# A hybrid decoder step on eight cores: order of the first transfers, warming products, transfer size in the FFN, and the strips of one state product

## The chip, the cores and the metric

The kernel runs on the 8 cores of one Trainium2 chip, in one launch. Each core computes its own tokens with all of the weights; the cores exchange nothing. The metric is the device time in microseconds of the slowest core.

## The reference, cut to what matters

One layer of a decoder, for a prompt of 256 tokens and 8 samples of 8 new tokens with 256 cached ones. Everything is float32.

```
h = rmsnorm(x);  z = h @ w_in            # 2048 x 11288: GLA q k v r, gate inputs, FoX q k v, two branch gates
o_gla = gated linear attention(q, k, v, log_a, state)     # 4 heads, dk 128, dv 256
o_fox = forgetting attention(q, k, v, log_f, paged cache) # 8 heads, 128
x = x + (sigmoid(gate_a)*(o_gla' @ w_pa) + sigmoid(gate_b)*(o_fox @ w_pb)) @ w_o
x = x + (silu(h2 @ w_gate) * (h2 @ w_up)) @ w_down        # h2 = rmsnorm(x), d_ff 5632
return rmsnorm(x), new keys, values, log_f, GLA states
```

## The kernel before, in words

**Work of a core.** A core owns 40 tokens (`MINE`: 8 sample tokens, 32 prompt tokens). Keys of all 264 tokens (`T`) are computed on every core, since its queries need them; values never are as such: the probabilities are multiplied with x first (`y`), and then with the weights.

**The stream of weights.** All large weights pass once through TensorE in 488 units of 128 x 1024 float32 (512 KB). The function `plan` writes the order of the units out by hand: kinds `key` (two units for each of 12 heads, 8 products of 128 x 264 in a unit), `block` (projections, 4 products on 40 columns in a unit), `gv` and `fv` (values of GLA and FoX), `down` (the down projection). The FFN (`J_FFN` onward) begins with unit 224. The units lie in a ring `weights_raw` of `RAW` = 16 slots, 8 MB. The SP queue loads two units (1 MB, 8 KB in each partition) with a transfer (`load`, L400) and waits before it until `units_done` says that TensorE has finished the two units 16 places earlier. Every slot pair has one semaphore `landed`.

**The order on each engine** is a loop over units u. In each round TensorE runs `multiply(u)`, and then side work that is due at fixed unit numbers: `AT_NARROW` (16 products with the narrow weights), `AT_SUM` (the sum of squares of x), `AT_JOIN`, `AT_ZA`, `AT_TOK` (transposes of x), `AT_QK`, `AT_Y` and `AT_Y_FOX` (products with x before the values), `AT_LOGITS`, `AT_FOX`. From `AT_JOIN` to `AT_EXPS` these numbers hang on each other. VectorE, ScalarE and GpSimd run the matching steps of the same loop.

**The start.** SP issues x in four pieces `xT` of 528 KB (4 of 16 feature tiles each), `narrow_w`, then the units in pairs. The plan begins with both halves of key tile 0, then both of key tile 1. ScalarE (L646) and VectorE (L946) scale each piece of x as it lands and square it. ScalarE's queue issues `rules` (544 KB) and `resid` (416 KB) between pieces (L649, L650). TensorE begins with `WARM` = 5 products of ones, which compute nothing that is used.

**The state product.** In the eight units `("gv", 0, i)` TensorE also multiplies `y[:, :, GH * OWN:MIX]`, 64 columns (`ZDK`), with the value weights of one head, in bank `MORE`, for the prompt's end state: one product of 64 columns for each of two feature tiles, the one on output rows 0 to 63, the other on 64 to 127, which VectorE adds later (`state_end`).

**The end.** The final norm, and y is stored in two halves by SP and ScalarE.

Of the kernel before, what the change touches and what calls it, by code (L numbers as in the profile page):

```python
# [14 lines left out]
P = 128  # L15
# [6 lines left out]
GH, DK, DV = 4, 128, 256  # L22
# [32 lines left out]


RAW = 16
PAIRS = RAW // 2
HALF = P // 2
PAIR = HALF + MINE  # L60
WIDE = BLOCK // 2
# [13 lines left out]
GROUPS = 2  # L75
ZDK = DK // 2
MIX = GH * OWN + ZDK
WARM = 5


def parts_of(job):
# [3 lines left out]
def plan():  # L85

    own = iter([("block", j, i) for j in range(J_PB) for i in range(parts_of(j))])
    units = [("key", n, i) for n in range(2) for i in range(2)]

    def blocks(n):  # L90
        units.extend(next(own) for _ in range(n))

    def key(n):
        units.extend(("key", n, i) for i in range(2))

    def values(kind, n):
# [12 lines left out]
    for n, after in zip(range(5, KEYS), (8, 6, 8, 6, 8, 8, 0)):  # L109
        key(n)  # L110
        blocks(after)
    left = list(own)
    units += left[:-8]
    for g in range(GROUPS):
        values("fv", g)
    units += left[-8:]
    for j in range(J_PB, J_FFN):
        units += [("block", j, i) for i in range(parts_of(j))]
    for b in range(FB):
        units += [("block", J_FFN + 2 * b + g, i) for g in range(2) for i in range(8)]  # L120
# [10 lines left out]
JOB_END = [PLAN.index(("block", j, parts_of(j) - 1)) for j in range(JOBS)]  # L131
DOWN_END = [PLAN.index(("down", FB - 1, 2 * m + 1)) for m in range(NBLOCK)]
AFTER = 8
UPS = range(J_FFN + 1, JOBS, 2)
TURNED = [*range(J_GATE_A), *range(J_PB, J_FFN), *UPS]

# [26 lines left out]
    return "block_taken", J_FFN - J_PA + b + 1  # L163


AT_NARROW = 0
AT_SUM = 1
AT_JOIN = 3
AT_ZA = AT_JOIN + 2
AT_FOX_SUMS = AT_ZA + 6  # L170
AT_TOK = AT_ZA + 8
# [46 lines left out]


def hybrid_step(nc, xT, x_tokens, page_rows, row_in_page, cache_kT, cache_v, cache_lf, state_gla, g_final, gains_in, rules_in, a2_in, w_narrow,  # L220
                w_key, w_gq, w_gla, w_fox, w_gates, w_pa, w_pb, w_out, w_gate_up, w_down, y_out, kT, v_prompt, v_sample, lfT, state_s, state_p):
    def source(u):
        kind, n, i = PLAN[u]
        if kind == "down":
            return w_down[(8 * n + i) // 2]
        if kind == "key":
            return w_key[(2 * n + i) // 2] if n < GH else w_fox[(2 * (n - GH) + i) // 2]
        if kind == "gv":
            return w_gla[(8 * n + i) // 2]
        if kind == "fv":  # L230
            return w_fox[(2 * FH + 8 * n + i) // 2]
        if n < J_FQ:
            return w_gq[(i) // 2]
        if n < J_R:
            return w_fox[(2 * FH + 16 + 8 * (n - J_FQ) + i) // 2]
        if n < J_GATE_A:
            return w_gla[(16 + 8 * (n - J_R) + i) // 2]
        if n < J_PA:
            return w_gates[(8 * (n - J_GATE_A) + i) // 2]
        if n < J_PB:  # L240
            return w_pa[(4 * (n - J_PA) + i) // 2]
        if n < J_OUT:
            return w_pb[(4 * (n - J_PB) + i) // 2]
        if n < J_FFN:
            return w_out[(8 * (n - J_OUT) + i) // 2]
        return w_gate_up[(8 * (n - J_FFN) + i) // 2]

    with ExitStack() as ctx:
        def sb(name, shape, dt=F32):
# [140 lines left out]
        landed = [ctx.enter_context(nc.semaphore(f"weights_landed_{s}")) for s in range(PAIRS)]  # L390

        block = ctx.enter_context(nc.Block())

        @block.sync
        def _(sp):
            def load(u):

                if u >= RAW:
                    sp.wait_ge(on["units_done"], u - RAW + 2)
                sp.dma_start(raw[:, u % RAW:u % RAW + 2, :].rearrange("p a b -> p (a b)"), source(u)).then_inc(landed[u % RAW // 2], 16)  # L400

            for c in range(4):
                sp.dma_start(x_raw[:, 4 * c:4 * c + 4, :], xT[:, 4 * c:4 * c + 4, :]).then_inc(on[f"x_landed_{c}"], 16)  # L403
            sp.dma_start(narrow_w, w_narrow).then_inc(on["narrow_landed"], 16)  # L404
            for u in range(0, UNITS, 2):
                load(u)
            sp.wait_ge(on["y_ready_first"], 1)
            sp.dma_start(y_out[:, 0:2, :], final[:, 0:2, :]).then_inc(on["y_stored"], 16)
            sp.wait_ge(on["y_stored"], 32)

        @block.gpsimd
        def _(pool):
# [39 lines left out]
            pool.dma_start(lfT, lf_rows[:, 0:MINE]).then_inc(on["lf_stored"], 16)  # L452
            pool.wait_ge(on["gv_read"], 1)
            pool.dma_start(state_p, state_end[:, :]).then_inc(on["state_prompt_stored"], 16)
            pool.wait_ge(on["states_read"], 2)
            pool.dma_start(state_s, states).then_inc(on["state_sample_stored"], 16)
            for g in range(GROUPS):
# [17 lines left out]
        def _(act):  # L475
# [187 lines left out]
        def _(dve):  # L663
# [307 lines left out]
        def _(pe):  # L971
# [25 lines left out]

            def multiply(u):
                kind, n, i = PLAN[u]
                pe.wait_ge(landed[u % RAW // 2], 16 * (u // RAW + 1))  # L1000

                def weights(at, columns):
                    return raw[:, u % RAW, at:at + columns]
# [20 lines left out]
                elif kind == "gv":  # L1024
# [272 lines left out]
def _paired(name, w):  # L1297

    if not name.startswith("w_") or name == "w_narrow" or w.shape[2] != WIDTH:
        return w  # L1300
    return w.reshape(-1, 2, P, WIDTH).transpose(0, 2, 1, 3).reshape(-1, P, 2 * WIDTH)


def _by_halves(x):
# [44 lines left out]
def _lay_out(inputs):  # L1349
# [16 lines left out]
        "w_fox": join(_tiles(w_in, [FK + DH * h for h in range(FH)]) + _blocks(w_in, [FV, FV + BLOCK], False) + _blocks(w_in, [FQ, FQ + BLOCK])),  # L1366
        "w_gates": join(_blocks(w_in, [GATE_A + c for c in whole] + [GATE_B + c for c in whole])),
        "w_pb": join(_blocks(a["w_pb"][0], whole)),
        "w_out": join(_blocks(a["w_o"][0], whole)),
        "w_gate_up": join([t for pair in zip(gate, up) for t in pair]),  # L1370
        "w_down": down.reshape(8 * FB, P, WIDTH),
    }
    shared = {n: np.ascontiguousarray(_paired(n, v)) for n, v in shared.items()}
    turns = []
    for core in range(CORES):

# [10 lines left out]
        for j in range(4):  # L1387
# [4 lines left out]
        turns.append({  # L1392
            "gains": gains,
            "a2": join([a["w_gla_a2"][0][:, thin], a["b_gla_a"][:, thin]]),
            "w_key": join(_tiles(w_in[:, GK + thin], [DK * h for h in range(GH)])),
            "w_gq": join(_blocks(w_in[:, GQ + thin], [0])),
            "w_gla": turns[-1]["w_gla"] if core % 2 else join(_blocks(w_in[:, GV + wide], [0, BLOCK], False) + _blocks(w_in[:, GR + wide], [0, BLOCK])),
            "w_pa": turns[-1]["w_pa"] if core % 2 else join(_blocks(a["w_pa"][0][wide, :], whole)),
        })
        turns[-1] = {n: np.ascontiguousarray(_paired(n, v)) for n, v in turns[-1].items()}  # L1400
    maps, positions = [], []
    for core in range(CORES):
        position, rules = _rules(core)
# [4 lines left out]
        if core % 2:  # L1408
# [10 lines left out]


ORDER = ("xT", "x_tokens", "page_rows", "row_in_page", "cache_kT", "cache_v", "cache_lf", "state_gla", "g_final", "gains", "rules", "a2", "w_narrow",
         "w_key", "w_gq", "w_gla", "w_fox", "w_gates", "w_pa", "w_pb", "w_out", "w_gate_up", "w_down")
# [42 lines left out]
```

## Time and profile before

| | us |
|---|---|
| three timed runs | 808.69, 810.4, 862.44 |
| their median | 810.4 |
| the profiled execution, its own time | 805.38 |
| its span, slowest core (core 5) | 803.4 |
| spans of the eight cores | 800.5, 795.8, 801.6, 802.8, 798.8, 803.4, 800.8, 802.5 |
| PE busy in the span | 612.6 |
| DVE, ACT, POOL busy | 88.8, 59.4, 15.3 |

The profile is of one execution on core 5; the trace holds all cores. PE is the matmul side of TensorE, PEld its weight load. Engines other than TensorE are busy for a ninth of the span or less, and the 16 DMA engines of the core are busy in nearly every slice.

### The profile page before, as it was taken

What the parts mean: (1) busy time and instruction counts of PE and PEld (TensorE: products, weight loads), DVE (VectorE), ACT (ScalarE), POOL (GpSimd) and SP (SyncE); (2) the same over time, 40 slices, a digit from 0 to 9 for tenths busy, and PEclk for the clock granted to TensorE, in tenths of its full rate; (3) what the DMA queues carried; (4) which work ended last, traced back from release to release, by engine and by line L of the source; (5) the groups of instructions that cost most, each with busy time, mean ns of one, the idle gap of its engine ahead of it and who ended that gap; (6) DMA issues with size and microseconds to landing.
All of it is one profiled execution on the core that took longest, in us unless ns stands there. A gap on an engine that the chain in (4) does not pass through costs nothing.

```text
span 803.4 us, 10740 instructions; the slowest of 8 cores (795.8 to 803.4 us)
## 1 busy us (share of the span) xinstructions
PE 612.6 (76%) x4940; PEld 342.0 (43%) x4940; DVE 88.8 (11%) x202; ACT 59.4 (7%) x141; POOL 15.3 (2%) x29
## 2 busy tenths in 40 slices
PE   3999999999999999766566665666666666666564
PEld 2756765576766655332232322332232323222232
DVE  4151131212212201100000000000000000000002
ACT  4040010100001100000100000000000000000001
POOL 3200000000000000000000000000000000000000
PEclk7999999999999999999999999999999999999998
DMA  8999999999999999999999999999999999999993
GB/s 262 342 339 344 334 337 306 322 333 341 347 330 345 334 305 326 342 339 346 325 342 346 343 330 334 338 349 344 321 343 345 348 340 326 344 345 343 332 345 110
DMA packets 37883, 264.44 MB, mean 329 GB/s; under 512 B 4558, under 2 KB 4558, under 8 KB 6607
## 3 DMA queue, kind: packets, MB, share of 16 engines
q1 hardware_dynamic: 35973, 258.51, 95.2%
q0 software_dynamic: 1344, 4.01, 1.5%
q10 hardware_dynamic: 522, 1.25, 0.5%
q8 instruction: 39, 0.64, 0.3%
q14 instruction: 5, 0.04, 0.0%
HBM read 262.40 MB, written 1.34 MB: 328 GB/s over the span
## 4 chain that ended last, share of the span: by engine, by line
DMA 56%; PE 43%; SPq 0%; issue 0%; DVE 0%; ACT 0%; DVEq 0%
PE banks L973 42%; DMA weights_raw<-in_w_gate_up 31%; DMA weights_raw<-in_w_down 17%; DMA weights_raw<-in_w_out 5%; DMA weights_raw<-in_w_key 2%; PE banks L976 1%; SPq L403 0%; ACT y L636 0%; DVE y L770 0%; ACT y L628 0%; SPq L404 0%; DVE resid L925 0%; ACT rms L490 0%; ACT rms L491 0%; DVE rms L933 0%
## 5 line engine op out<-in xcount | busy, mean ns | idle before, releaser
L973 PE MATMUL banks<-weights_raw,area 128*40 128x256 f32 x2368 | 288.2, 386 | 167.7 <-DMA weights_raw<-in_w_gate_up 100.7
L973 PEld LDWEIGHTS banks<-weights_raw,area 128*40 128x40 f32 x2368 | 134.5, 117 | 316.9 <-DMA weights_raw<-in_w_gate_up 141.3
L973 PE MATMUL banks<-weights_raw,x_in 128*40 128x256 f32 (+2 forms) x1024 | 131.1, 425 | 0.9 <-DVE y L770 0.9
L973 PE MATMUL banks<-x_in,weights_raw 128*128 128x264 f32 x384 | 92.9, 402 | 11.5 <-DMA weights_raw<-in_w_key 11.5
L973 PEld LDWEIGHTS banks<-x_in,weights_raw 128*128 128x128 f32 x384 | 75.0, 198 | 28.5 <-DMA weights_raw<-in_w_key 12.2
L973 PEld LDWEIGHTS banks<-weights_raw,x_in 128*40 128x40 f32 (+2 forms) x1024 | 55.4, 115 | 43.0 <-issue 10.8
L875 DVE SCALAR_TENSOR_TENSOR y<-banks,rms,y 104x256 f32<-104x256 f32 x11 | 5.3, 484 | 377.2 <-PE banks L973 377.2
L973 PE MATMUL banks<-weights_raw,y 128*32 128x128 f32 (+2 forms) x416 | 30.0, 317 | 0.0
L973 PEld LDWEIGHTS banks<-weights_raw,y 128*32 128x32 f32 (+1 forms) x416 | 16.5, 112 | 19.4 <-issue 15.4
L605 ACT ACTIVATE y<-banks,rms 104x256 f32<-104x256 f32 x11 | 5.2, 476 | 206.9 <-PE banks L973 206.9
L973 PE MATMUL banks<-weights_raw,fox_in 128*40 128x256 f32 x128 | 14.8, 381 | 2.6 <-DMA weights_raw<-in_w_pb 2.6
L973 PE MATMUL banks<-weights_raw,gla_in 128*40 128x256 f32 x128 | 16.0, 384 | 0.0
L973 PE MATMUL banks<-probs_t,x_tok 128*128 128x256 f32 x64 | 16.0, 392 | 0.0
L619 ACT ACTIVATE area<-banks 128x160 f32<-128x160 f32 x11 | 3.4, 305 | 168.6 <-PE banks L976 168.6
L882 DVE RECIPROCAL gates<-exps 104x256 f32<-104x256 f32 x8 | 14.0, 1753 | 0.3
L973 PEld LDWEIGHTS banks<-probs_t,x_tok 128*128 128x128 f32 x64 | 11.5, 189 | 4.5 <-issue 3.2
L973 PE MATMUL banks<-mix,x_tok 128*128 128x192 f32 x64 | 12.5, 339 | 0.0
L973 PEld LDWEIGHTS banks<-mix,x_tok 128*128 128x128 f32 x64 | 10.2, 189 | 3.2 <-issue 3.2
L973 PEld LDWEIGHTS banks<-weights_raw,fox_in 128*40 128x40 f32 x128 | 7.6, 117 | 8.8 <-DMA weights_raw<-in_w_pb 3.5
L973 PEld LDWEIGHTS banks<-weights_raw,gla_in 128*40 128x40 f32 x128 | 7.0, 116 | 6.9 <-issue 2.9
L591 ACT ACTIVATE exps<-banks,rstd_tok 104x256 f32<-104x256 f32 x8 | 3.8, 476 | 76.0 <-PE banks L973 76.0
L770 DVE COPY y<-banks 128x384 f32<-128x384 f32 (+1 forms) x8 | 5.0, 625 | 34.6 <-PE banks L973 34.6
(217 smaller groups left out, 205.5 us busy)
## 6 DMA issues: line engine op xcount, KB each, us to landing
weights_raw<-in_w_gate_up SPq DMA_DIRECT2D x88, 1024.0 KB, 22.8
weights_raw<-in_w_down SPq DMA_DIRECT2D x44, 1024.0 KB, 22.9
weights_raw<-in_w_gates SPq DMA_DIRECT2D x32, 1024.0 KB, 14.2
weights_raw<-in_w_fox SPq DMA_DIRECT2D x24, 1024.0 KB, 16.2
weights_raw<-in_w_gla SPq DMA_DIRECT2D x16, 1024.0 KB, 17.2
weights_raw<-in_w_out SPq DMA_DIRECT2D x16, 1024.0 KB, 22.4
weights_raw<-in_w_pa SPq DMA_DIRECT2D x8, 1024.0 KB, 14.7
weights_raw<-in_w_pb SPq DMA_DIRECT2D x8, 1024.0 KB, 11.1
```

The lines of the kernel that those rows point to most:

```text
L591: act.activation(exps[0:PAIR, j % 2, :], result, ACT.Exp, scale=rstd_tok[0:PAIR, 5:6]).then_inc(on["block_copied"], 1)
L605: act.activation(silu_g[:, 0, :], result, ACT.Silu, scale=rms[:, 0, 1:2]).then_inc(on["block_copied"], 1)
L619: act.activation(hidden[b % 2][:, :, :], turned(), ACT.Copy).then_inc(on["turned_copied"], 1)
L770: dve.tensor_copy(y[:, 2 * b:2 * b + 2, 0:width], bank3(5 + b % 2, 0, 2, width)).then_inc(on["y_ready_dve"], 1)
L875: dve.scalar_tensor_tensor(out=hidden_tok[:, b % 2, :], in0=result, scalar=rms[:, 0, 1:2], in1=silu_g[:, 0, :], op0=ALU.mult, op1=ALU.mult ...
L882: dve.reciprocal(gates[:, j - J_GATE_A, :], e).then_inc(on["gate_ready"], 1)
L973: return pe.matmul(out, lhsT, rhs, start=start, stop=stop, skip_group_check=True)
L976: return pe.transpose(out, in_, ident[0:rows, 0:rows])
```

## The change

1. `units` begins with the first half of key tiles 0 and 1, then the second half of both. SP issues a piece of x and a single unit (512 KB) in turn, four times, then `narrow_w`, then `rules` (which left ScalarE's queue), then the pairs.
2. `WARM` goes from 5 to 9; `AT_NARROW` from 0 to 3, `AT_SUM` from 1 to 4, `AT_JOIN` from 3 to 7, and what hangs on them (`AT_ZA`, `AT_FOX_SUMS`, `AT_TOK`, `AT_EXPS`) with it.
3. From unit 224 to unit 483 a transfer takes four units (2 MB, 16 KB in each partition): 65 transfers. The last four units go by twos. The wait before a transfer is for `units_done` at u - 16 + n. Each slot has its own semaphore.
4. The weights lie in two tensors in the order of the transfers (`w_turn`, by head turn and core, and `w_all`) instead of ten.
5. `resid` is loaded by GpSimd's queue, behind the store of the prompt's state.
6. The state product is issued as two products of 32 columns where there was one of 64, on 32 output rows each.

```diff
-WARM = 5
+WARM = 9
-    units = [("key", n, i) for n in range(2) for i in range(2)]
+    units = [("key", n, i) for i in range(2) for n in range(2)]
+AT_FFN = PLAN.index(("block", J_FFN, 0))
+SINGLES = 4
+def transfers():
+    out = [(u, 1) for u in range(SINGLES)]
+    u = SINGLES
+    while u < UNITS:
+        n = 4 if AT_FFN <= u < UNITS - 4 else 2
+        out.append((u, n))
+        u += n
+    return out
-AT_NARROW = 0
-AT_SUM = 1
-AT_JOIN = 3
+AT_NARROW = 3
+AT_SUM = 4
+AT_JOIN = AT_SUM + 3
-            def load(u):
+            def load(u, n):
                 if u >= RAW:
-                    sp.wait_ge(on["units_done"], u - RAW + 2)
-                sp.dma_start(raw[:, u % RAW:u % RAW + 2, :].rearrange("p a b -> p (a b)"), source(u)).then_inc(landed[u % RAW // 2], 16)
-            for c in range(4):
-                sp.dma_start(x_raw[:, 4 * c:4 * c + 4, :], xT[:, 4 * c:4 * c + 4, :]).then_inc(on[f"x_landed_{c}"], 16)
+                    sp.wait_ge(on["units_done"], u - RAW + n)
+                s = u % RAW
+                sp.dma_start(raw[:, s:s + n, :].rearrange("p a b -> p (a b)"), source(u, n)).then_inc(landed[s], 16)
+            for u, n in TRANSFERS[:SINGLES]:
+                sp.dma_start(x_raw[:, 4 * u:4 * u + 4, :], xT[:, 4 * u:4 * u + 4, :]).then_inc(on[f"x_landed_{u}"], 16)
+                load(u, n)
             sp.dma_start(narrow_w, w_narrow).then_inc(on["narrow_landed"], 16)
-            for u in range(0, UNITS, 2):
-                load(u)
+            sp.dma_start(rules[:, :], rules_in).then_inc(on["rules_landed"], 16)
+            for u, n in TRANSFERS[SINGLES:]:
+                load(u, n)
...
             pool.dma_start(state_p, state_end[:, :]).then_inc(on["state_prompt_stored"], 16)
+            pool.dma_start(resid[:, :, :], x_tokens).then_inc(on["resid_landed"], 16)
...
-                if c == 2:
-                    act.dma_start(rules[:, :], rules_in).then_inc(on["rules_landed"], 16)
-                    act.dma_start(resid[:, :, :], x_tokens).then_inc(on["resid_landed"], 16)
...
-                    if u == KEY_END[n] + 1:
+                    if u == max(KEY_END[n] + 1, AT_SUM + 1):
...
-                pe.wait_ge(landed[u % RAW // 2], 16 * (u // RAW + 1))
+                slot, times = ARRIVAL[u]
+                pe.wait_ge(landed[slot], 16 * times)
...
-                            done = add(psum[HALF * m:HALF * m + ZDK, MORE, 0:DV], y[:, 2 * i + m, GH * OWN:MIX], weights(BLOCK * m, DV),
-                                       start=first, stop=last)
+                            for e in range(2):
+                                of = GH * OWN + 32 * e
+                                done = add(psum[strip(2 * m + e), MORE, 0:DV], y[:, 2 * i + m, of:of + 32], weights(BLOCK * m, DV),
+                                           start=first, stop=last)
```

## Rows read from the trace of the kernel before

**Rows 1.** The page: data rate in 40 slices of 20 us, and its sum.
```profile
GB/s 262 342 339 344 334 337 306 322 333 341 347 330 345 334 305 326 342 339 346 325 342 346 343 330 334 338 349 344 321 343 345 348 340 326 344 345 343 332 345 110
DMA packets 37883, 264.44 MB, mean 329 GB/s; under 512 B 4558, under 2 KB 4558, under 8 KB 6607
```
**Rows 2.** The chain that ended last, core 5: start us, us, what.
```profile
3.29 13.88 DMA weights_raw<-in_w_key
17.22 32.71 PE banks L973 x203
...
321.85 19.40 DMA weights_raw<-in_w_out
```
**Rows 3.** Stretches, core 4: length; PE, PEld, DVE, ACT, POOL busy (count); granted clock; DMA share; GB/s.
```profile
120.00:160.00 40.00, 40.00 (x349) 23.41 (x348) 7.19 (x17) 4.40 (x12) 0.98 (x2) 1.00 0.99 331
...
280.00:320.00 40.00, 39.12 (x568) 21.64 (x566) 4.21 (x8) 3.57 (x11) 1.60 (x3) 1.00 0.98 326
```
**Rows 4.** Stretches, core 5, the other core of that pair.
```profile
120.00:160.00 40.00, 40.00 (x345) 22.84 (x342) 7.02 (x15) 4.42 (x12) 0.60 (x1) 0.96 0.97 314
...
280.00:320.00 40.00, 39.12 (x558) 22.15 (x560) 3.35 (x6) 3.82 (x11) 1.61 (x3) 1.00 0.96 317
```
**Rows 5.** Short stretches, core 5.
```profile
135.00:140.00 5.00, 5.00 (x37) 3.29 (x37) 0.43 (x1) 0.00 (x0) 0.00 (x0) 1.00 0.73 234
...
285.00:290.00 5.00, 4.32 (x77) 2.44 (x81) 0.86 (x2) 0.00 (x0) 0.00 (x0) 1.00 0.79 279
```
**Rows 6.** A short stretch, core 0.
```profile
290.00:295.00 5.00, 5.00 (x99) 2.83 (x92) 0.00 (x0) 0.00 (x0) 0.00 (x0) 1.00 0.71 180
```
**Rows 7.** The same stretch, core 1.
```profile
290.00:295.00 5.00, 5.00 (x100) 2.95 (x96) 0.40 (x1) 0.96 (x2) 0.00 (x0) 1.00 0.99 365
```
**Rows 8.** The page, DMA issues: count, KB each, median us from issue to landing.
```profile
weights_raw<-in_w_gate_up SPq DMA_DIRECT2D x88, 1024.0 KB, 22.8
...
weights_raw<-in_w_pb SPq DMA_DIRECT2D x8, 1024.0 KB, 11.1
```
**Rows 9.** Timeline of core 5, the start: start us, us, what [idle before].
```profile
1.12 4.64 PE L973 MATMUL banks<-ones 128*128 128x256 f32 x10 [1.12 <-POOL ones L420]
...
8.41 0.62 DVE L946 TENSOR_SCALAR x_in<-area,gains 128x264 f32<-128x264 f32 x2 [2.88 <-DMA area<-in_xT]
...
12.67 0.62 DVE L946 TENSOR_SCALAR x_in<-area,gains 128x264 f32<-128x264 f32 x2 [1.07 <-DMA area<-in_xT]
...
17.22 6.67 PE L973 MATMUL banks<-x_in,weights_raw 128*128 128x264 f32 x16 [11.46 <-DMA weights_raw<-in_w_key]
23.81 2.00 PE L973 MATMUL banks<-x_in,area 128*32 128x264 f32 x32
25.74 3.83 PE L973 MATMUL banks<-x_in,weights_raw 128*128 128x264 f32 x16
29.85 7.28 PE L973 MATMUL banks<-x_in,weights_raw 128*128 128x264 f32 x32
```
**Rows 10.** Timeline of TensorE, core 5, where unit 20 begins.
```profile
62.28 1.06 PE L973 MATMUL banks<-weights_raw,x_in 128*40 128x256 f32 x8
```
**Rows 11.** Stretches of 2 us at the start, core 5.
```profile
6.00:8.00 2.00, 0.00 (x0) 0.00 (x0) 0.00 (x0) 0.79 (x1) 0.00 (x0) 1.00 0.91 243
...
10.00:12.00 2.00, 0.00 (x0) 0.00 (x0) 1.59 (x3) 1.90 (x4) 0.00 (x0) 0.50 0.71 237
12.00:14.00 2.00, 0.00 (x0) 0.00 (x0) 1.33 (x3) 1.71 (x4) 0.00 (x0) 0.50 1.03 361
```
**Rows 12.** Timeline of TensorE, core 5: first records of `gv` 0, and what follows it.
```profile
117.43 0.41 PE L973 MATMUL banks<-weights_raw,y 128*32 128x256 f32 x2
...
130.00 6.28 PE L973 MATMUL banks<-x_in,weights_raw 128*128 128x264 f32 x27
```
**Rows 13.** The same for `gv` 1, and what follows it.
```profile
142.62 0.41 PE L973 MATMUL banks<-weights_raw,y 128*32 128x256 f32 x2
...
149.66 3.65 PE L973 MATMUL banks<-weights_raw,x_in 128*40 128x256 f32 x32
```
**Rows 14.** Timeline of TensorE, core 5, the last units.
```profile
786.69 1.93 PE L973 MATMUL banks<-weights_raw,area 128*40 128x256 f32 x16 [0.96 <-DMA weights_raw<-in_w_down]
...
790.72 5.34 PE L973 MATMUL banks<-weights_raw,area 128*40 128x256 f32 x32 [2.10 <-DMA weights_raw<-in_w_down]
```

More of the change, by code:

```diff
@@ L57 @@
 RAW = 16
-PAIRS = RAW // 2
 HALF = P // 2
@@ L133, with by_turn @@
 AFTER = 8
+AT_FFN = PLAN.index(("block", J_FFN, 0))
+SINGLES = 4
+def by_turn(unit):
+    kind, n, _ = unit
+    return kind == "gv" or kind == "key" and n < GH or kind == "block" and (n == J_GQ or J_R <= n < J_GATE_A or J_PA <= n < J_PB)
+def transfers():
[6 more added lines that the diff above has]
+    return out
+TRANSFERS = transfers()
+ARRIVAL = {u: (first % RAW, sum(f % RAW == first % RAW and f <= first for f, _ in TRANSFERS)) for first, n in TRANSFERS for u in range(first, first + n)}
+PLACE = {first: sum(by_turn(v) == by_turn(PLAN[first]) for v in PLAN[:first]) for first, _ in TRANSFERS}
 UPS = range(J_FFN + 1, JOBS, 2)
@@ L220, in hybrid_step, with source @@
 def hybrid_step(nc, xT, x_tokens, page_rows, row_in_page, cache_kT, cache_v, cache_lf, state_gla, g_final, gains_in, rules_in, a2_in, w_narrow,
[L221 to L246, printed above, removed]
+                w_turn, w_all, y_out, kT, v_prompt, v_sample, lfT, state_s, state_p):
+    def source(u, n):
+        at = P * WIDTH * PLACE[u]
+        return (w_turn if by_turn(PLAN[u]) else w_all)[at:at + P * WIDTH * n].rearrange("(p c) -> p c", p=P)
     with ExitStack() as ctx:
@@ L389, in hybrid_step @@
         on = {name: ctx.enter_context(nc.semaphore(name)) for name in SIGNALS}
-        landed = [ctx.enter_context(nc.semaphore(f"weights_landed_{s}")) for s in range(PAIRS)]
+        landed = [ctx.enter_context(nc.semaphore(f"weights_landed_{s}")) for s in range(RAW)]
         block = ctx.enter_context(nc.Block())
@@ L1294, in _blocks, with _stream @@
     return [w[:, c:c + BLOCK][:, order].reshape(n, 2, P, BLOCK).transpose(0, 2, 1, 3).reshape(n, P, WIDTH) for c in columns]
[L1297 to L1301, printed above, removed]
+def _stream(units, turn):
+    return np.concatenate([np.stack([units[PLAN[u][:2]][PLAN[u][2]] for u in range(first, first + n)], axis=1).reshape(-1)
+                           for first, n in TRANSFERS if by_turn(PLAN[first]) == turn])
 def _by_halves(x):
@@ L1365, in _lay_out @@
         "w_narrow": narrow.reshape(KT, P, 32).transpose(1, 0, 2),
[L1366 to L1371, printed above, removed]
-    }
-    shared = {n: np.ascontiguousarray(_paired(n, v)) for n, v in shared.items()}
+    }
+    everywhere = {}
+    for h in range(FH):
+        everywhere["key", GH + h] = _tiles(w_in, [FK + DH * h])[0]
+    for g in range(GROUPS):
+        everywhere["fv", g] = _blocks(w_in, [FV + BLOCK * g], False)[0]
+        everywhere["block", J_FQ + g] = _blocks(w_in, [FQ + BLOCK * g])[0]
+    for b in range(NBLOCK):
+        everywhere["block", J_GATE_A + b], everywhere["block", J_GATE_B + b] = _blocks(w_in, [GATE_A + BLOCK * b, GATE_B + BLOCK * b])
+        everywhere["block", J_PB + b], = _blocks(a["w_pb"][0], [BLOCK * b])
+        everywhere["block", J_OUT + b], = _blocks(a["w_o"][0], [BLOCK * b])
+    for b in range(FB):
+        everywhere["block", J_FFN + 2 * b], everywhere["block", J_FFN + 2 * b + 1] = gate[b], up[b]
+        everywhere["down", b] = down[b].reshape(8, P, WIDTH)
+    shared = {n: np.ascontiguousarray(v) for n, v in shared.items()}
+    shared["w_all"] = _stream(everywhere, False)
     turns = []
@@ L1394, in _lay_out @@
             "a2": join([a["w_gla_a2"][0][:, thin], a["b_gla_a"][:, thin]]),
[L1395 to L1398, printed above, removed]
-        })
-        turns[-1] = {n: np.ascontiguousarray(_paired(n, v)) for n, v in turns[-1].items()}
+        })
+        if core % 2 == 0:
+            of_heads = {("gv", c): _blocks(w_in[:, GV + wide], [BLOCK * c], False)[0] for c in range(2)}
+            of_heads.update({("block", J_R + c): _blocks(w_in[:, GR + wide], [BLOCK * c])[0] for c in range(2)})
+            of_heads.update({("block", J_PA + b): w for b, w in enumerate(_blocks(a["w_pa"][0][wide, :], whole))})
+        of_core = {("key", h): w for h, w in enumerate(_tiles(w_in[:, GK + thin], [DK * h for h in range(GH)]))}
+        of_core["block", J_GQ] = _blocks(w_in[:, GQ + thin], [0])[0]
+        turns[-1] = {n: np.ascontiguousarray(v) for n, v in turns[-1].items()}
+        turns[-1]["w_turn"] = _stream({**of_heads, **of_core}, True)
     maps, positions = [], []
@@ L1421 @@
 ORDER = ("xT", "x_tokens", "page_rows", "row_in_page", "cache_kT", "cache_v", "cache_lf", "state_gla", "g_final", "gains", "rules", "a2", "w_narrow",
-         "w_key", "w_gq", "w_gla", "w_fox", "w_gates", "w_pa", "w_pb", "w_out", "w_gate_up", "w_down")
+         "w_turn", "w_all")
 RESULTS = {"y": (PAIR, NBLOCK, WIDE), "kT": (P, FH, MINE), "v_prompt": (OWN, FH * DH), "v_sample": (NT, FH * DH), "lfT": (FH, MINE),
```

## The prediction

> **What bounds the kernel now.** I read the page's slices first, then the chain, then stretches core by core, then the timeline of the start and of the places where the data rate drops.
>
> The slices show a core that moves data nearly all the time: 264.44 MB in 803.4 us, some 340 GB/s in most slices, and three sorts of exception [rows 1]: the first slice (262), two at 120 to 160 us (306, 322), and one at 280 to 300 (305). The chain tells the two halves apart [rows 2]. From 17.22 us on it runs in TensorE, and from 321.85 us it runs in transfers of weights: in the first 320 us TensorE is behind its transfers, after that it waits for each one. TensorE being behind costs nothing by itself, since the ring holds 16 units and SP goes on filling it. It costs where the whole ring has landed and no slot is free: then the DMA engines have nothing to do. That is what the short stretches show: share 0.73 at 135 to 140 us, 0.79 at 285 to 290 us on core 5 [rows 5], 0.71 on core 0 at 290 to 295 us [rows 6]. While core 0 is down to 180 GB/s there, core 1 moves 365 [rows 7]. So the two cores of a pair draw on one source: what one leaves, the other gets in part. The ends of such a kernel go by bytes of the pair over the pair's rate, some 680 GB/s (twice the 340), plus the time that the pair moves less.
>
> The loss by idle slots, for the pair of the slowest core: at 120 to 160 us 331 and 314 GB/s, at 280 to 320 us 326 and 317 [rows 3, 4]. Against 678 that is (678 - 645)/678 x 40 = 1.9 us and (678 - 643)/678 x 40 = 2.1 us, together 4.0 us. For core 5 alone against 339 it is 2.9 and 2.6, 5.5 us. These are the bounds of what a TensorE that is early enough can win; I take 4.3, near the pair's, as both cores end by their shared source.
>
> **The start, part by part.** Now TensorE begins its first keys at 17.22 us, the granted clock is 0.5 at 10 to 14 us [rows 11], and the first eight products last 6.67 us, where the next eight last 3.83 and sixteen last 7.28 [rows 9]. Unit 4 begins after them, at 37 us or a little later.
>
> After the change: in the first 20 us 5.24 MB were moved [rows 1], 0.29 MB a us from 2 us on. The second piece of x (1.13 MB with the gains) could be scaled at 8.41 us, the fourth (2.2 MB) at 12.67 [rows 9]: 2.5 and 3.1 us behind 2 + bytes/0.29. I add 2.7. The second piece of x is now behind 1.65 MB and lands at 10.4 us, the fourth behind 3.8 MB at 17.8, the fourth single unit behind 4.3 MB at 19.6, `narrow_w` at 20.5, `rules` (5.1 MB) at 22.4. TensorE: first half of key 0 done by 12.3 us, first half of key 1 by 15.9 (3.6 us for eight products at full clock), the third unit waits for the last piece of x and is done by 20.2, the fourth by 23.8, the narrow products 2.0 us [rows 9] later, 25.8. Units 4 and 5 are queued on SP behind `rules` and end at 6.2 MB; at 0.34 MB a us past 20 us they land at 25.5, just in time. So unit 4 begins some 11 us earlier.
>
> Five products of ones last 4.64 us [rows 9]; nine at that price last 8.4 and end at 9.5 us, before the second piece of x and while the first single unit arrives (2 + 1.1/0.29 + 2.7 = 8.5 us). They are hidden behind that transfer; without cover they would be 3.7 us. TensorE went idle at 5.8 us before and had the lower clock at 10; after the change no gap that long is left, so the first keys should run at 2.4 and not 1.2 GHz. The later `AT_` numbers keep their distances, but three block units (3 x 1.06 us) instead of two key units now lie over the chain from the sum to `AT_JOIN`; a wait there of 1 us at most costs nothing, by the next step.
>
> How much of the 11 us lasts? Unit 20 began at 62.28 us [rows 10], 25 us after unit 4, so it could begin at 51 us. By 52 us 16.1 MB have been moved [rows 1]; x, `narrow_w`, `rules` and GpSimd's states and cache take about 5.7 of it, which leaves 10.4 MB, 20 units. So there TensorE meets its data and waits a little, and is 10 us ahead of before. From there on the long key units set it behind again, as before.
>
> **The state product.** A `gv` 0 unit lasts (130.00 - 117.43)/8 = 1.57 us [rows 12], a `gv` 1 unit, which has no state product, (149.66 - 142.62)/8 = 0.88 [rows 13]. Two products of 64 columns thus cost 0.69 us. In the `gv` 1 unit four products of 256 and two of 512 output columns share the four strips: 0.11 us for each 256. Four more of 32 columns would cost 0.44, a gain of 0.25 x 8 = 2.0 us of TensorE. From the other side, if each of the four cost as much as one of 64 does (0.345), it would be 0.69 x 8 = 5.5 us lost. I take the gain, as they go to four strips in turn like the others.
>
> So TensorE comes 10 to 12 us earlier to the two places. The ring ran out there for 4 to 5.5 us in all. Even with the 5.5 us lost and those 4 regained by DMA, some us of lead are left, and the idle slots vanish: -4.3 us.
>
> **What moves without a gain.** Bytes and their rate stay. `rules` and `resid` were taken from a full queue and go to a full queue; `resid` is first needed at about 350 us and lands near 140, ahead of `state_s`, for which nothing in the loop waits. The first 20 us may change both ways: at 10 to 12 us, when ScalarE's two transfers begin, the share falls to 0.71 [rows 11], and that gap (0.6 us) may go; but x with its rows of 4 KB moves at 243 GB/s where pairs of units move at 361 [rows 11], and the four single units now have rows of 4 KB too. 2.1 MB at 243 instead of 340 would take 2.5 us more. They lie in one piece in memory, unlike x, so I take +0.5, with -0.6 to +2.5 as bounds.
>
> **2 MB transfers.** TensorE is busy 1.93 us for two units [rows 14], and the pair of units arrives in 3.1. With four units: 6.2 us apart, 3.9 busy. When it takes up four units, twelve are in flight or queued, and when it is done some 9.5, 5 MB. Transfers of `w_pb` landed 11.1 us after issue, others in the FFN 22.8 [rows 8]; 11.1 us at 0.33 MB a us is 3.7 MB ahead, and the rate held then. So the coarser ring starves nobody. At the end, units 480 to 483 are worked off in 3.9 us while the next pair lands after 2.5 to 3.1; that delays the last pair by 0 to 1 us: +0.3. On core 5 now the last four units run together anyway (x32, 5.34 us) [rows 14]. I give the larger transfers no rate of their own: the 365 GB/s of core 1 [rows 7] with the same 1 MB transfers says that 340 is the pair's limit and not a price of the transfer.
>
> The Trainium skill, in "DMA: Bandwidth & Descriptors", section "Bandwidth", says otherwise of one core alone: 341 GB/s for 1 MB and 425 for 16 MB. A fixed price and a slope through these two would be an estimate of 381 GB/s for 2 MB, and 401 us of FFN stream would become 358. The same section gives each core of a pair about 358 GB/s when both stream, and there the trace agrees better, with 340.
>
> **Sum.** 805.4 - 4.3 + 0.5 + 0.3 = 801.9 us against the profiled execution. The two close timed runs of before are 808.7 and 810.4, some 4 us above that execution, so against them the same sum gives 809.5 - 3.5 = 806.
>
> **Rivals.** (a) Nothing is won: the lead is there, but the start loses what the ring wins (single units at x's rate, +2.5, and a pair gain of only 4.0 with a coarse end of +1): 809 to 810 us. For it: the start is slow in all that has 4 KB rows. Against: one piece in memory. Chance 0.17.
> (b) Faster by more: each 1 MB transfer has a gap of its own, which comes half as often. If 365 GB/s were the rate without gaps, a transfer of 1.049 MB takes 2.87 instead of 3.08 us; 65 gaps of 0.21 us fewer are 14 us: 806 - 14 = 792. Against: core 1 reached 365 only while core 0 was down [rows 6, 7]. Chance 0.08. The Trainium skill's figures for one core alone, above, would favour it.
> (c) Slower: rows of 16 KB in one partition stream worse than rows of 8 KB, as the spread of a transfer over memory and over the DMA engines changes. 136 MB go so, 401 us at 340. The change is slower by 2% from 323 GB/s down (422 us, +21 - 3.5 = +17); at 315 the stream takes 433 us and the kernel 838. No row shows a row length above 8 KB, and from 4 to 8 KB it went the other way. Chance 0.05.
> (d) The forecast: 0.70.
>
> The forecast's own range is 801 to 809. For 8 in 10 I go from 796, part of the way to (b), to 811, past (a). Faster by over 2%, about what a measurement can tell from no change, would need (b) at full size; slower needs (c): 0.05 and 0.05, and 0.90 within.
>
> **What the profile after would show.** First keys from about 9 to 10 us at the full clock, unit 4 at 25 to 28 us. A first wait of TensorE for weights before 60 us. `gv` 0 units of 1.3 us. No stretch at 120 to 160 or 280 to 320 with a DMA share under 0.95 and slices of about 340 there. FFN slices between 335 and 345 as before. The forecast is wrong if the FFN slices change by more than 1% either way, if the first slice falls well under 262, or if the share still dips although TensorE is early.

## The result, and the profile after

| | before | changed |
|---|---|---|
| median of the timed runs | 808.69 (5 runs) | 802.54 (5 runs) |
| ratio, 95% interval | | 0.9931 (0.991 to 0.9951) |
| span, slowest core | 803.4 (core 5) | 802.1 (core 3) |
| PE busy | 612.6 | 634.9 |

Now and then a run of either kernel comes out some 3 to 7% longer, with the cores of one die or both late; ratios here and below leave these runs out, and each compares a kernel with the kernel before on the same chip.

The page of the changed kernel, data rate in slices of 20 us and the sum:

```profile
GB/s 249 332 338 340 340 328 334 345 328 337 342 335 346 333 335 334 336 340 339 341 339 336 338 343 342 336 347 335 342 341 342 342 341 339 346 340 344 340 338 67
DMA packets 28821, 264.43 MB, mean 330 GB/s; under 512 B 3561, under 2 KB 3561, under 8 KB 6122
```

Against [rows 1]: the slices of 306 and 305 are gone on this core, the first is a little lower, the number of packets is down by 9000 for the same bytes. The chain that ended last (start us, us, what) has the same shape as [rows 2], but for a stretch of transfers at 25 to 56 us that was not there, and an end in TensorE:

```profile
24.91 30.65 DMA weights_raw<-in_w_all
...
79.86 12.05 PE banks L975 x80
...
117.60 45.09 PE banks L975 x372
...
316.98 19.42 DMA weights_raw<-in_w_all
...
784.74 10.05 PE banks L975 x64
```

The start, timeline of TensorE on core 3 (start us, us, what [idle before]), which answers to [rows 9]:

```profile
1.12 6.36 PE L975 MATMUL banks<-ones 128*128 128x256 f32 x18 [1.12 <-POOL ones L424]
8.81 2.05 PE L975 MATMUL banks<-x_in,weights_raw 128*128 128x264 f32 x8 [1.33 <-DMA weights_raw<-in_w_turn]
11.60 13.28 PE L975 MATMUL banks<-x_in,weights_raw 128*128 128x264 f32 x56 [0.74 <-ACT x_in L651]
24.81 1.99 PE L975 MATMUL banks<-x_in,area 128*32 128x264 f32 x32
26.73 1.06 PE L975 MATMUL banks<-weights_raw,x_in 128*40 128x256 f32 x8
...
41.52 1.93 PE L975 MATMUL banks<-weights_raw,x_in 128*40 128x256 f32 x16 [1.52 <-DMA weights_raw<-in_w_all]
...
46.47 3.57 PE L975 MATMUL banks<-weights_raw,x_in 128*40 128x256 f32 x16 [2.69 <-DMA weights_raw<-in_w_all]
...
51.03 1.93 PE L975 MATMUL banks<-weights_raw,x_in 128*40 128x256 f32 x16 [0.69 <-DMA weights_raw<-in_w_all]
...
55.61 1.06 PE L975 MATMUL banks<-weights_raw,x_in 128*40 128x256 f32 x8 [2.06 <-DMA weights_raw<-in_w_all]
```

Unit 4 begins at 26.73 us, 11 us earlier than before, and the first keys run at the higher of TensorE's two clocks (granted clock 1.00 from 8 to 26 us). But TensorE then catches up with its data four times, waits 7.0 us for weights, and does part of the work after the waits at half the clock (3.57 us for sixteen records that take 1.93 otherwise; the granted clock was 0.82 and 0.75 in two stretches of 4 us from 44 us on). At 79.86 us it begins the same products that it began at 79.77 us before (same piece of the old chain, core 5, 80 records):

```profile
79.77 12.05 PE banks L973 x80
```

The place at `gv` 0, timeline of core 3, first and following records (before: [rows 12]):

```profile
117.53 0.41 PE L975 MATMUL banks<-weights_raw,y 128*32 128x256 f32 x2
...
128.01 5.16 PE L975 MATMUL banks<-x_in,weights_raw 128*128 128x264 f32 x22
```

(128.01 - 117.53)/8 = 1.31 us for a unit, 0.26 less than before. And the two short stretches of [rows 5], core 3 (length; PE, PEld, DVE, ACT, POOL busy; granted clock; DMA share; GB/s):

```profile
135.00:140.00 5.00, 5.00 (x46) 2.74 (x46) 0.43 (x1) 0.00 (x0) 0.00 (x0) 1.00 0.99 302
285.00:290.00 5.00, 5.00 (x99) 2.82 (x93) 0.00 (x0) 0.00 (x0) 0.00 (x0) 1.00 0.97 339
```

The first hole is filled on every core: in the stretch 135 to 140 us the share was 0.69 to 0.91 over the eight cores before, and is 0.97 to 1.02 now. The second is not. At 285 to 290 us it was 0.66 to 0.98 before; in this trace it is 0.89 to 1.01, but in a second trace of the changed kernel (after_again, below) 0.74 to 0.99. Core 3 of that trace:

```profile
285.00:290.00 5.00, 5.00 (x100) 3.00 (x96) 0.00 (x0) 0.00 (x0) 0.00 (x0) 1.00 0.74 243
```

The slices also show something that was not forecast: in the FFN they are up a little. One core doesn't settle that, since the two cores of a pair share what they get. The table therefore adds the rates of the eight cores, from the stretches of each trace (GB/s; the FFN column is the mean of 400:500, 500:600 and 600:700 us). "FFN row" is the length of the row that a transfer writes in one partition in the FFN; the kernels are explained in the next section.

| kernel | FFN row, KB | 0:20 | 120:160 | 280:320 | FFN | ratio to before, interval |
|---|---|---|---|---|---|---|
| before | 8 | 2063 | 2568 | 2549 | 2721 | 1 |
| changed, two traces | 16 | 2040, 2050 | 2681, 2690 | 2629, 2599 | 2735, 2742 | 0.9931 (0.991 to 0.9951), 0.9944 (0.9922 to 0.9966) |
| a_ffn1mb | 8 | 2056 | 2703 | 2554 | 2724 | 0.9999 (0.9984 to 1.0014) |
| a_state64 | 16 | 2044 | 2644 | 2546 | 2747 | 0.9978 (0.996 to 0.9997) |
| a_startold | 16 | 2071 | 2640 | 2611 | 2750 | 0.9952 (0.9925 to 0.9979) |
| b_state32 | 8 | 2054 | 2683 | 2515 | 2727 | 0.9985 (0.9968 to 1.0002) |
| a_all_old | 8 | 2074 | 2597 | 2604 | 2720 | 1.0016 (0.9992 to 1.004) |
| a_ffn2mb_8k | 8 | 2063 | 2693 | 2586 | 2714 | 1.0016 (0.9997 to 1.0036) |
| a_ffn1mb_gate4 | 8 | 2052 | 2688 | 2577 | 2718 | 0.9984 (0.997 to 0.9999) |
| a_ffn2mb_alone | 16 | 2078 | 2603 | 2569 | 2754 | 0.9959 (0.9944 to 0.9973) |
| a_ffn512k | 4 | 2048 | 2703 | 2598 | 2664 | 1.0078 (1.0064 to 1.0091) |
| a_ffn4mb | 32 | 2035 | 2710 | 2572 | 2642 | 1.0141 (1.0124 to 1.0159) |
| a_all2mb | 16 | 2037 | 2665 | 2284 | 2761 | 1.0044 (1.003 to 1.0058) |

### The profile page after: what moved, and what is told of

It is laid out like the page before. It is cut to its first block, busy times and chain, and to the rows that moved or that the text cites. A ratio compares the mean times of both kernels' runs of the same rounds, so it can differ in the third digit from the quotient of the medians.

```text
span 802.1 us, 10757 instructions; the slowest of 8 cores (794.6 to 802.1 us)
## 1 busy us (share of the span) xinstructions
PE 634.9 (79%) x4980; PEld 359.3 (45%) x4980; DVE 88.6 (11%) x202; ACT 59.1 (7%) x141; POOL 15.8 (2%) x30
## 2 busy tenths in 40 slices
DMA packets 28821, 264.43 MB, mean 330 GB/s; under 512 B 3561, under 2 KB 3561, under 8 KB 6122
## 4 chain that ended last, share of the span: by engine, by line
DMA 56%; PE 42%; SPq 0%; issue 0%; DVE 0%; ACT 0%; DVEq 0%
DMA weights_raw<-in_w_all 55%; PE banks L975 41%; DMA weights_raw<-in_w_turn 2%; PE banks L978 1%; SPq L402 0%; SPq L405 0%; ACT y L641 0%; DVE y L772 0%; ACT y L633 0%; DVE resid L927 0%; ACT rms L496 0%; ACT rms L495 0%; DVE rms L935 0%; DVE rms L677 0%; DVE rms L676 0%
## 5 line engine op out<-in xcount | busy, mean ns | idle before, releaser
L975 PE MATMUL banks<-weights_raw,area 128*40 128x256 f32 x2368 | 311.6, 420 | 145.5 <-DMA weights_raw<-in_w_all 145.3
L975 PEld LDWEIGHTS banks<-weights_raw,area 128*40 128x40 f32 x2368 | 151.0, 128 | 298.9 <-DMA weights_raw<-in_w_all 181.5
L975 PE MATMUL banks<-x_in,weights_raw 128*128 128x264 f32 x384 | 89.0, 389 | 2.6 <-DMA weights_raw<-in_w_turn 1.3
L975 PEld LDWEIGHTS banks<-x_in,weights_raw 128*128 128x128 f32 x384 | 71.7, 190 | 18.6 <-DMA weights_raw<-in_w_turn 2.3
L975 PE MATMUL banks<-weights_raw,y 128*32 128x128 f32 (+1 forms) x448 | 27.9, 318 | 0.0
L975 PEld LDWEIGHTS banks<-weights_raw,y 128*32 128x32 f32 x448 | 17.7, 110 | 14.7 <-issue 9.4
```

Source lines behind the costliest of these rows:

```text
L975: return pe.matmul(out, lhsT, rhs, start=start, stop=stop, skip_group_check=True)
```

## The experiments

Three theories: **ring** (the forecast: slots ran out at two places, and the shorter state product with the early start ends that), **size** (the larger FFN transfers move faster), **start** (the new order of the first 20 us).

**Take each part out.** FFN back to 1 MB:

```diff
-        n = 4 if AT_FFN <= u < UNITS - 4 else 2
+        n = 2
```

> The changed kernel with the FFN units in 1 MB transfers again, all else as changed. Three theories of the 0.69% won (ratio 0.993). Ring: the data engines no longer run out of free slots at 120 to 160 and 280 to 320 us, since the state product is 2 us shorter; then this edit costs nothing, ratio 0.993, and the pair rate from 400 to 700 us is unchanged. Size: fewer, larger transfers raise the pair's rate in the FFN by some 0.5% (680.5 to 684 GB/s between the two traces), 2 us; then ratio 0.9955 and 680 GB/s. Start: the new order of the first transfers gives it; ratio 0.993.

The whole gain is gone: 0.9999, and the FFN rate is that of before. The hole at 120 to 160 us stays filled (2703), and yet nothing is won by it that can be measured. The edit cost 4.4 to 5.5 us, more than twice what the size theory had given it (2 us, 0.9955).

The state product on 64 columns again, in the changed kernel:

```diff
-                            for e in range(2):
-                                of = GH * OWN + 32 * e
-                                done = add(psum[strip(2 * m + e), MORE, 0:DV], y[:, 2 * i + m, of:of + 32], weights(BLOCK * m, DV),
+                            done = add(psum[HALF * m:HALF * m + ZDK, MORE, 0:DV], y[:, 2 * i + m, GH * OWN:MIX], weights(BLOCK * m, DV),
...
```

> The changed kernel with the state product on 64 columns again. Ring: TensorE loses 2.1 us at 117 to 130 us, the share falls again below 0.9 at 135 to 140 us and the time rises by 1.5 to 2.5 us, ratio 0.9955. Size and start theories: no change, 0.993.

0.9978 on one chip, where the changed kernel has 0.9931 and 0.9944 on others: 0.3 to 0.5% apart, with intervals that overlap at 0.996. The hole comes back in part. At 135 to 140 us core 3 is down, while the shares of the other seven are 0.95 to 1.03:

```profile
135.00:140.00 5.00, 5.00 (x38) 3.20 (x38) 0.43 (x1) 0.00 (x0) 0.00 (x0) 1.00 0.88 259
```

The start of before in the changed kernel (order of x and units, `rules` on ScalarE's queue, `WARM` 5, `AT_NARROW` 0, `AT_SUM` 1, `AT_JOIN` 3), in part:

```diff
-WARM = 9
+WARM = 5
-    units = [("key", n, i) for i in range(2) for n in range(2)]
+    units = [("key", n, i) for n in range(2) for i in range(2)]
-SINGLES = 4
+SINGLES = 0
...
```

> The changed kernel with the start of before: x in four pieces, then pairs of units, both halves of key 0 first, rules from ScalarE's queue, 5 products of ones, the old AT_ numbers; FFN in 2 MB, state product on 32 columns and resid on GpSimd's queue stay. The lead of 11 us at unit 4 was gone by unit 24 in the changed kernel (both kernels are at the same product at 79.8 us on the slowest core), so ring and size theories expect no change, ratio 0.993 within 0.002. Start theory: back to 0.998 or more.

0.9952, an interval that holds both values of the changed kernel. The new start, with its 11 us of lead at unit 4, is worth nothing that can be measured. On the same chip its ratio lies 0.0026 under that of a_state64, 2.1 us with intervals that overlap, though its rate at 120 to 160 us is no higher (2640 against 2644). So if the two differ in time, it isn't by the first hole.

**One part alone.** The kernel before with the state product on 32 columns, the reverse of the diff above:

> The kernel before with nothing but the state product on 32 columns. Ring theory: gv 0 units last 1.31 instead of 1.57 us, the share at 135 to 140 us rises above 0.9, and the time falls by 1.5 to 2.5 us: ratio 0.9975. Size and start theories: no change, 1.000.

0.9985, a little over half of the gain that the ring theory gave, and its interval ends at 1.0002: no gain is shown. The stretch of the hole on core 3 has a share of 1.00, from 0.75 in the trace of before:

```profile
135.00:140.00 5.00, 5.00 (x52) 2.65 (x52) 0.00 (x0) 0.15 (x1) 0.00 (x0) 1.00 1.00 336
```

Over the eight cores the share in this stretch is 0.87 to 1.00, under 0.95 on four. The other kernels of the table fill in the picture: 0.69 to 1.01 with the old start and 64 columns (three traces), 0.97 to 1.03 with the old start and 32 columns in a_startold, and nowhere under 0.96 with the new start and 32 columns (seven traces with pairs ahead of the FFN). So the first hole shrinks with 32 columns. The new start may help too (a_state64, 0.88 to 1.03), but the traces with the old start scatter too much to show it.

**A mark for the second chip**, the changed kernel itself:

> The changed kernel itself, as the mark for the others of this chip. On the first chip its ratio was 0.9931. If the FFN transfers of 2 MB carry the gain, as the 0.9999 of the changed kernel without them says, the ratio here is 0.993 to 0.996, and the sum over the eight cores in the FFN (400 to 700 us) is above 2730 GB/s.

0.9944. Next to it on the same chip ran a kernel that was to have the 2 MB transfers alone. Its edit undid the start and the state product, but by a mistake also the transfer size, so read its expectation as that of another kernel:

```diff
-        n = 4 if AT_FFN <= u < UNITS - 4 else 2
+        n = 2
-WARM = 9
+WARM = 5
...
```

> Transfers of 2 MB in the FFN alone: start, rules, warming products and state product as before (the two weight tensors in the order of the transfers stay, and resid on GpSimd's queue). Size theory: most of the gain, ratio 0.994 to 0.997, sum in the FFN above 2735 GB/s, dips at 120 to 160 and 280 to 320 us as before. Ring theory: 1.000, and 2720 GB/s.

1.0016, with an interval that holds 1. What it does tell: the two new tensors of weights, a semaphore for each slot and the move of `resid` to GpSimd's queue win nothing that can be measured.

**What about the size?** Two things change with it: the row in a partition (8 to 16 KB), and the rhythm (slots come back in fours, half as many transfers and semaphore writes). First the 2 MB transfer with rows of 8 KB, the data laid out in memory as two blocks one behind the other:

```diff
+        if n == 4:
+            return flat_rows.rearrange("(b p c) -> p b c", b=2, p=P)
...
+                if n == 4:
+                    to = raw[:, s:s + n, :].rearrange("p (c a) b -> p c (a b)", c=2)
...
```

> The changed kernel, its 2 MB transfers each made of two blocks with rows of 8 KB (128 + 128 pieces of 8 KB) instead of 128 rows of 16 KB. If the gain of the larger transfer lies in the longer row, it is gone: ratio 1.000, 2720 GB/s. If it lies in the fewer transfers (fewer semaphore writes, slots handed back in fours), it stays: as the changed kernel on this chip, 0.993 to 0.996.

1.0016 with the changed kernel at 0.9944 on the same chip, and the packets of the slowest core rise from 28,821 to 37,141, which is 8,320 or 65 x 128 more: each row of 16 KB has become two. The gain is in the row. (Whether its length in memory or in the partition counts can't be told: the edit halves both.) One hundred us of the FFN on core 0 of this kernel, and then of the one that has only the transfers with rows of 16 KB (a_ffn2mb_alone, below):

```profile
500.00:600.00 100.00, 78.70 (x528) 36.98 (x526) 1.45 (x3) 1.85 (x5) 0.00 (x0) 0.76 1.00 338
```

```profile
500.00:600.00 100.00, 70.82 (x534) 34.89 (x532) 1.45 (x3) 1.86 (x5) 0.00 (x0) 0.90 1.00 344
```

The share is 1.00 in both, and the rates are 338 and 344. A full share doesn't say that the engines move all they can.

Then the rhythm without the row, two transfers of 1 MB back to back after a wait for four units:

```diff
-                    sp.wait_ge(on["units_done"], u - RAW + n)
+                    at = u - u % 4 if AT_FFN <= u < UNITS - 4 else u
+                    sp.wait_ge(on["units_done"], at - RAW + (4 if AT_FFN <= u < UNITS - 4 else n))
```

> The changed kernel with 1 MB transfers in the FFN, but SP waits for four units and then issues two transfers back to back: the rhythm of the 2 MB transfers with the size of the old ones. If the rhythm gives the gain, 0.993 to 0.996; if the size or the row does, 1.000 and 2720 GB/s.

0.9984 with an FFN rate of 2718: no rate from the rhythm. Its small gain is of the size of b_state32's. Next to a_ffn2mb_8k on the same chip it also shows what the larger transfer costs. Rows and rate are the same (2718 and 2714, 0.6 us), yet it is 2.6 us faster, with intervals that just touch. It takes up its last pair of units at 785.8 to 791.7 us and is done 1.93 us later, on every core; a_ffn2mb_8k works off its last eight units in one go of 7.1 to 8.8 us on seven of eight. So some 2 us seem to go with the larger transfer, and the end is one place where the two traces differ.

**The larger rows alone**, with the start and the state product of before:

> Transfers of 2 MB in the FFN with the start, the warming products and the state product of before (weight tensors in the order of the transfers and resid on GpSimd's queue stay). The kernel a_all_old, which was meant to be this one, had 1 MB transfers in the FFN too, through a mistake in its edit, so its 1.0016 says that the new tensors and the move of resid are worth nothing. Row theory (rows of 16 KB raise the FFN's rate from 2720 to 2740 GB/s over the eight cores): 3 to 4 us less than a_all_old, ratio 0.997 to 0.998, with dips at 120 to 160 and 280 to 320 us. If it needs the shorter state product to work: 1.000.

0.9959, more than expected: 3.3 us against before, with both holes still there (2603, 2569). With b_state32's 0.9985 the product is 0.9944, which is what the changed kernel has. The parts add up within the intervals, and the rows are the only one of them that is clear of noise by itself.

**Dose.** Rows of 4 KB, 512 KB in a transfer (`n = 1` in the FFN):

> The changed kernel with single units of 512 KB and rows of 4 KB in the FFN. Row theory, if the price is by the row: halving the rows from 16 to 8 KB took 0.8% of the rate, so from 8 to 4 KB it takes another 1.6%, 2680 GB/s in the FFN and a ratio of 1.012 to 1.016. If only rows above 8 KB matter: 1.000.

1.0078, rate 2664. Shorter rows cost, as the row theory says. The rate fell by a little more than expected (2.1% from 2721, where 1.6% was expected); the time rose by less: 1.012 to 1.016 was expected, and it is 0.8% against a_ffn1mb, 6.4 us, where the rate gives 401 x 2.1% = 8.4 us. Why the time rose by less is open. And rows of 32 KB (`n = 8` while u < UNITS - 8):

> The changed kernel with 32 transfers of 4 MB in the FFN, rows of 32 KB, the last eight units by twos. Row theory: half of the remaining price goes, another 0.4% of the rate, 2752 GB/s and a ratio of 0.991 to 0.993. Against it: eight units are worked off in 7.7 us while the ring holds only one other transfer (12 us), so the DMA queue holds down to 4 us of work; if that is too little, the share falls below 1 and the time rises above 1.000.

1.0141: slower, by the second reason given. Core 0, with the share now a little under 1:

```profile
500.00:600.00 100.00, 62.13 (x470) 31.39 (x470) 1.45 (x3) 1.91 (x5) 0.00 (x0) 0.85 0.98 329
```

A ring of 8 MB holds two such transfers; while TensorE works off one, only the other is left in the queue. In short stretches this can be seen: of 400 stretches of 2 us (500 to 600 us, eight cores) 118 have a share under 0.90, at 277 GB/s on average, where the changed kernel has 8 and 13 in its two traces. Whether rows of 32 KB by themselves would be faster still, these traces can't tell: 27 of the stretches have a share of 0.99 to 1.01, at 342 GB/s, where the changed kernel has 341.5 and 343.8. And at the end the last units came late and in a lump, timeline of TensorE, core 3:

```profile
776.63 9.92 PE L975 MATMUL banks<-weights_raw,area 128*40 128x256 f32 x64 [6.90 <-DMA weights_raw<-in_w_all]
788.99 3.49 PE L975 MATMUL banks<-weights_raw,area 128*40 128x256 f32 x16 [2.44 <-DMA weights_raw<-in_w_all]
792.40 0.47 PE L978 MATMUL banks<-rules,y 104*128 104x104 f32 x2
792.80 12.29 PE L975 MATMUL banks<-weights_raw,area 128*40 128x256 f32 x112
```

**Larger rows ahead of the FFN too:**

```diff
-        n = 4 if AT_FFN <= u < UNITS - 4 else 2
+        n = 4 if u % 4 == 0 and 16 <= u < UNITS - 4 and len({by_turn(v) for v in PLAN[u:u + 4]}) == 1 else 2
```

> The changed kernel with 2 MB transfers also ahead of the FFN wherever four units of one tensor lie together at a slot divisible by four (46 more). Row theory: 0.8% of the rate over some 200 us, 1.5 us, ratio 0.992. Ring theory: there TensorE is behind, and a transfer that must wait for four free slots starts up to 3.6 us later where keys are multiplied; then the dips at 120 to 160 and 280 to 320 us come back, and the ratio is 0.995 to 0.998.

1.0044: slower, and beyond what either theory gave. A transfer must wait for four free slots where TensorE is the slower side, and at 280 to 320 us the share is far down. Core 0:

```profile
280.00:320.00 40.00, 39.13 (x537) 22.32 (x533) 4.31 (x8) 4.04 (x10) 1.58 (x3) 1.00 0.83 285
```

That is 2284 GB/s over all cores where the changed kernel has 2629 and 2599, 40 x (2614 - 2284)/2720 = 4.9 us, and 2605 against some 2700 at 20 to 120 us, 3.5 us more. Together they are the 8 to 9 us between 1.0044 and the changed kernel. None of the kernels tried is faster than the changed one beyond its interval.

## Why the prediction was right or wrong

The total came out near: 806 forecast, 802.5 measured; a gain of 3.5 us forecast, 5.6 and 4.5 measured (0.9931 and 0.9944). Its make-up was wrong, and that the sum fits is in part luck: a term of 4.0 us that was put at nothing stands against holes that were taken too large and an end that was taken too small. (Against the profiled execution the same sum gave 801.9, and the changed kernel's took 803.9.) By the traces of the changed kernel the terms are -2.5 to -2.9 for the two places, -4.0 for the rows and +0.2 for the start, -6.3 to -6.7 us; some 2 us at the end, as between a_ffn1mb_gate4 and a_ffn2mb_8k, make it -4.3 to -4.7, near the 4.5 and 5.6 that were measured. The prediction's own sign of error, FFN slices that change by more than 1%, was as wide as the effect that it missed, and did not warn.

**Idle slots at two places, -4.3 us: right in kind, too large.** At 120 to 160 us the sum of the cores rises from 2568 to 2681, (2681 - 2568)/2720 x 40 = 1.7 us, and this follows the state product from kernel to kernel: 2681 to 2710 with 32 columns in eight traces, 2568 to 2644 with 64 in four; only a_startold (2640) and a_all2mb (2665), both with 32 columns and 2 MB transfers in the FFN, lie lower, and a_startold's share there is 0.99 to 1.01 on every core, so its missing rate is not one of idle slots. At 280 to 320 us it is 1.2 us, from 2549 to 2629 (0.7 us in the second trace), but there kernels of either sort scatter from 2515 to 2629, and the share falls to 0.89 or less on some core in every trace; what sets that place stays open. As a time, the state product alone gave 1.2 us that is not clear of noise (0.9985), and its absence in the changed kernel 2.7 to 3.8 us across chips, with intervals that overlap. The forecast took the whole of both holes, with TensorE 10 to 12 us earlier at them. It came to `gv` 0 at 117.3 us for 117.7 (means of the eight cores), and to the products after its wait for VectorE at the second place at 283.0 for 284.9.

**The lead of TensorE: right at unit 4, wrong by unit 20.** The start came as worked out (first keys at 8.8 us, unit 4 at 26.7 for 25.8, first wait before 60 us). The step "TensorE meets its data and waits a little, and is 10 us ahead of before" failed: unit 20 began at 60.34 us, 1.9 us ahead of before, and at 79.8 us nothing was left.

```profile
60.34 1.06 PE L975 MATMUL banks<-weights_raw,x_in 128*40 128x256 f32 x8
```

It took 20 units as landed by 52 us, from bytes moved; unit 18 was waited for until 55.61 us. At the start it had itself added 2.7 us from bytes moved to data ready; here it did not, and with them the 52 us would have been 54.7. It put unit 20 25 us after unit 4, as before, though with `AT_TOK` four of the seven sets of transposes of x had moved behind unit 20, which brings TensorE to its data 2 us sooner still. And it left out the lower clock after the waits. 7.0 us of waits and some 3 us at half clock, less those 2 us, are most of the 9 us of lead that were lost. In time the new start then gave nothing that a_startold could show, though by the shares at 135 to 140 us it may have helped to fill the first hole.

**The state product, 2.0 us of TensorE: right** (1.31 us for a unit, 8 x 0.26 = 2.1 us).

**2 MB transfers, nothing: wrong, and the largest term.** The step was "340 is the pair's limit and not a price of the transfer", read from core 1 at 365 GB/s while its partner was down. That row shows that the cores of a pair share; it does not show that longer rows can't raise the pair's rate. With rows of 16 KB six traces have 2735 to 2761 in the FFN, with rows of 8 KB six have 2714 to 2727, with 4 KB 2664. Means 2748 and 2721: 1.0% of 401 us, 4.0 us. Rival (b) had the sign, but its gap for each transfer is not it either: a_ffn2mb_8k has the fewer transfers and no gain. A price for each row, an estimate, fits both steps. A DMA engine of the core handles 2080 rows of 4 KB, 1040 of 8 or 520 of 16 in those 136.3 MB; at an eighth of the three sums, 333, 340.1 and 343.5 GB/s, they take 409.3, 400.8 and 396.8 us. 8.5 us for 1040 rows and 4.0 us for 520 are 8.2 and 7.7 ns for a row. (The kernel with rows of 4 KB has smaller transfers too, so the first step is less clean than the second, where a_ffn2mb_8k keeps the two apart.) Why a row costs that much no run shows.

The Trainium skill ("DMA: Bandwidth & Descriptors", section "Bandwidth") gives about 10.5 ns for each packet, as the time of a 4 KB transfer over its 64 packets. That is not the 8 ns above, which are for a row on each of 16 engines at once: by the packets of the whole core, 16,640 fewer with rows of 8 KB than of 4, the 8.5 us are 0.5 ns for one, and no run here shows the page's figure. Its figures for whole transfers, an estimate of 381 GB/s for 2 MB, were of one core alone; here it was 343.5 with both cores of a pair running.

**The first 20 us, +0.5: right in sign**, (2063 - 2040)/2720 x 20 = 0.2 us.

**The end, +0.3: too small.** The step "the next pair lands after 2.5 to 3.1 us" failed: the last pairs had landed by the time they were due, and no core waited for them. The trace of the changed kernel shows it on core 3:

```profile
775.84 5.95 PE L975 MATMUL banks<-weights_raw,area 128*40 128x256 f32 x48
784.74 10.03 PE L975 MATMUL banks<-weights_raw,area 128*40 128x256 f32 x64 [2.95 <-DMA weights_raw<-in_w_all]
```

The last eight units run in one go of 7.1 to 10.0 us on every core, where before seven of eight cores waited half a us for the last pair and were done 1.93 us after it. The data stops earlier now: from 780 to 796 us the eight cores together moved 19.9 MB before and 11.8 MB now, 3.0 us less at 2720 GB/s (4.3 us in the second trace). TensorE was done with its last unit at 793.5 us before and 791.2 now, as the mean of the cores. So the gain of the rows and holes at the data engines is larger than what is left in the time. Pairs for the last 16 units instead of the last four look like the next edit. That was not tried.

## What to carry to other kernels

In a kernel bound by its stream of weights, first compare the rate for different row lengths in a partition; here a DMA share of 1.00, and a partner core that sped up when the other idled, did not mean that the rate was at its limit. Larger transfers paid only where TensorE was waiting, and only while the ring held four of them; they cost where TensorE was behind (a_all2mb), with a ring of two (a_ffn4mb), and at the very end. A trace of one core can show a hole filled that is still there in the next trace: look at all cores and at a second trace. A head start on the consumer is worth nothing if the stream cannot keep up with it: work out unit by unit when its data lands before counting on it.

## What the runs showed of the hardware that was not expected

A price of about 8 ns for each row and DMA engine (an estimate from the rates with 4, 8 and 16 KB), still there with both cores of a pair streaming and every engine at full share. And TensorE's granted clock in the FFN: at 500 to 600 us it was 0.97 to 1.00 in the kernels with 1 MB and slots in twos, 0.95 to 1.00 with 1 MB and slots in fours, and 0.76 to 0.95 with 2 MB transfers, though TensorE does the same work. Core 0 of the changed kernel:

```profile
500.00:600.00 100.00, 67.12 (x518) 33.08 (x516) 1.45 (x3) 1.86 (x5) 0.00 (x0) 0.91 1.00 342
```

With 2 MB transfers TensorE waits for four units and then works them off together, in 3.65 us at the higher clock and in 5.3 where part of it falls to the lower one. It costs nothing while TensorE is the faster side, and it does at the end, where the eight units took 10.0 and 8.8 us on two cores and 7.1 on the others.
